# Two expert layers of a transformer: the next round's gate product is issued before a round's down product, and token transposes move ahead of the hidden-state transpose

## The diff under test

Only the list of steps changes. Seven things move in each expert layer: gates 1, 3, 5 and 7 go in front of downs 0, 2, 4 and 6 (and so of downs 8, 9 and 10 where those follow), and lift 2 goes in front of turn 0. The weight stream and the copies out of PSUM follow the same list, so they take the new order. No operation is added or removed.

```diff
 STEPS = (
-    ("gate", 0), ("up", 0), ("lift", 8), ("turn", 0), ("lift", 2), ("down", 0),
-    ("gate", 1), ("up", 1), ("lift", 3), ("turn", 1), ("gate", 8), ("down", 1),
-    ("gate", 2), ("up", 8), ("up", 2), ("lift", 9), ("turn", 2), ("turn", 8), ("down", 2), ("down", 8),
-    ("gate", 3), ("up", 3), ("lift", 4), ("turn", 3), ("gate", 9), ("down", 3),
-    ("gate", 4), ("up", 9), ("up", 4), ("lift", 5), ("turn", 4), ("turn", 9), ("down", 4), ("down", 9),
-    ("gate", 5), ("lift", 10), ("up", 5), ("lift", 6), ("turn", 5), ("gate", 10), ("down", 5),
-    ("gate", 6), ("up", 6), ("lift", 7), ("up", 10), ("turn", 6), ("turn", 10), ("down", 6), ("down", 10),
-    ("gate", 7), ("up", 7), ("spread", 0), ("turn", 7), ("down", 7))
+    ("gate", 0), ("up", 0), ("lift", 8), ("lift", 2), ("turn", 0), ("gate", 1), ("down", 0),
+    ("up", 1), ("lift", 3), ("turn", 1), ("gate", 8), ("down", 1),
+    ("gate", 2), ("up", 8), ("up", 2), ("lift", 9), ("turn", 2), ("turn", 8), ("gate", 3), ("down", 2), ("down", 8),
+    ("up", 3), ("lift", 4), ("turn", 3), ("gate", 9), ("down", 3),
+    ("gate", 4), ("up", 9), ("up", 4), ("lift", 5), ("turn", 4), ("turn", 9), ("gate", 5), ("down", 4), ("down", 9),
+    ("lift", 10), ("up", 5), ("lift", 6), ("turn", 5), ("gate", 10), ("down", 5),
+    ("gate", 6), ("up", 6), ("lift", 7), ("up", 10), ("turn", 6), ("turn", 10), ("gate", 7), ("down", 6), ("down", 10),
+    ("up", 7), ("spread", 0), ("turn", 7), ("down", 7))
```

## The computation

```python
def hierarchical_moe(hin, w_group, b_group, w_router, b_router, w_gate, w_up, w_down):
    ...
    flat_idx = g_idx * EXPERTS_PER_GROUP + e_idx      # two of 16 experts for each token
    gates = jnp.sum(jax.nn.one_hot(flat_idx, N_EXPERTS, dtype=jnp.float32)
                    * (g_w * e_w)[..., None], axis=1)
    y = jnp.zeros((b * s, d), jnp.float32)
    for e in range(N_EXPERTS):
        hid = jax.nn.silu(xt @ w_gate[e]) * (xt @ w_up[e])   # 1024 -> 512
        y = y + gates[:, e:e + 1] * (hid @ w_down[e]).astype(jnp.float32)   # 512 -> 1024
    return y.astype(hin.dtype).reshape(b, s, d)
```

## Baseline

| what | value |
|---|---|
| time, median of 3 runs (lowest to highest) | 2588.06 us (2581.13 to 2588.6) |
| the profiled execution | 2590.36 us, span 2588.7 us |
| TensorE (PE) busy | 2422.8 us, 94% of the span |
| VectorE, ScalarE, GpSimd busy | 892.1, 485.8, 65.5 us |
| DMA | 567.62 MB, mean 219 GB/s |
| granted TensorE clock, mean | 0.97 of full speed |
| chain that ended last | PE 82%, DMA 10%, VectorE 4% of the span |

### One profiled run, no edit

One profiled execution on the slowest core, in us unless ns is written; L12 is line 12 of the kernel. 1 busy time (PEld: TensorE's weight loads), 2 busy tenths in 40 slices (PEclk: granted clock), 3 DMA queues, 4 the chain that ended last, 5 costly groups with the idle time before them and its releaser, 6 DMA issues.

```text
span 2588.7 us, 27742 instructions
## 1 busy us (share of the span) xinstructions
PE 2422.8 (94%) x10954; PEld 1575.2 (61%) x10954; DVE 892.1 (34%) x2178; ACT 485.8 (19%) x1111; POOL 65.5 (3%) x107
## 2 busy tenths in 40 slices
PE   7999999989999999999999999999889879988986
PEld 5688547767864776874686874667323338742333
DVE  1425661453465232465333465322200017220001
ACT  2320002233100222100223100222111122311111
POOL 1000000000000000000000010000000000000000
PEclk9989999789999999999999999999999999999999
DMA  9427543312764423674433684342899894379986
GB/s 364 182 102 277 224 163 149 118 45 100 262 255 162 163 98 115 229 274 162 163 131 106 236 332 162 135 177 94 357 361 355 351 373 164 114 318 422 368 346 260
DMA packets 68049, 567.62 MB, mean 219 GB/s; under 512 B 7241, under 2 KB 9602, under 8 KB 20306
## 3 DMA queue, kind: packets, MB, share of 16 engines
q1 hardware_dynamic: 47232, 470.87, 47.5%
q0 software_dynamic: 15696, 83.24, 8.4%
q10 hardware_dynamic: 4994, 11.74, 1.2%
HBM read 688.99 MB, written 26.45 MB: 276 GB/s over the span
## 4 chain that ended last, share of the span: by engine, by line
PE 82%; DMA 10%; DVE 4%; ACT 1%; issue 1%; SPq 0%; POOL 0%; POOLq 0%; ACTq 0%; DVEq 0%
PE work L465 65%; PE acc L465 15%; DMA weight_ring<-in_stream 5%; DMA big<-expert_rows,row_index 1%; DMA ada_ring<-in_stream 1%; PE acc L519 1%; DMA bias<-in_stream 1%; PE work L519 1%; DMA expert_rows<-oT 1%; DMA bias<-bias_copies 1%; DMA bias_copies<-bias_rows 0%; DMA bias_rows<-att 0%; DVE att L2191 0%; DVE att L2045 0%; DVE oT L1888 0%
## 5 line engine op out<-in xcount | busy, mean ns | idle before, releaser
L465 PE MATMUL work<-hT,weight_ring 128*128 128x256 f32 x3264 | 712.3, 380 | 4.5 <-DVE att L2039 2.2
L465 PEld LDWEIGHTS work<-hT,weight_ring 128*128 128x128 f32 x3264 | 619.4, 190 | 92.5 <-issue 9.0
L465 PE MATMUL work<-weight_ring,big 128*64 128x512 f32 (+1 forms) x1232 | 287.1, 610 | 33.0 <-DMA weight_ring<-in_stream 22.3
L465 PE MATMUL work<-weight_ring,att 128*64 128x512 f32 (+2 forms) x688 | 207.9, 596 | 2.5 <-DMA weight_ring<-in_stream 1.5
L465 PEld LDWEIGHTS work<-weight_ring,big 128*64 128x64 f32 (+1 forms) x1232 | 86.2, 128 | 170.4 <-issue 170.3
L1445 ACT ACTIVATE big<-work 128x512 f32<-128x512 f32 (+1 forms) x125 | 72.2, 596 | 579.0 <-PE work L465 406.3
L465 PE MATMUL work<-weight_ring,hT 128*128 128x512 f32 x288 | 132.0, 611 | 16.0 <-DMA weight_ring<-in_stream 10.3
L465 PE MATMUL work<-oT,weight_ring 128*128 128x256 f32 x640 | 146.2, 388 | 0.0
L2552 DVE TENSOR_TENSOR big<-work,big 128x512 f32<-128x512 f32 x16 | 11.1, 692 | 390.8 <-PE work L465 390.8
L465 PEld LDWEIGHTS work<-weight_ring,att 128*64 128x64 f32 (+2 forms) x688 | 66.4, 139 | 117.5 <-issue 102.9
L465 PEld LDWEIGHTS work<-oT,weight_ring 128*128 128x128 f32 x640 | 123.7, 195 | 19.3 <-issue 2.2
(11 more groups left out here) (327 smaller groups left out, 2615.5 us busy)
## 6 DMA issues: line engine op xcount, KB each, us to landing
weight_ring<-in_stream SPq DMA_DIRECT2D x120, 2048.0 KB
weight_ring<-in_stream SPq DMA_DIRECT2D x226, 1024.0 KB, 8.0
ada_ring<-in_stream SPq DMA_DIRECT2D x56, 1024.0 KB
bias<-in_stream SPq DMA_DIRECT2D x56, 1024.0 KB
ada_ring<-in_ada_stream POOLq DMA_DIRECT2D x48, 1024.0 KB, 6.8
expert_rows<-oT POOLq DMA_DIRECT2D x20, 512.0 KB, 8.5
hT<-token_rows ACTq DMA_DIRECT2D x18, 512.0 KB, 7.8
token_rows<-bias POOLq DMA_DIRECT2D x11, 512.0 KB, 16.7
```

The costliest lines, as they stand in the source:

```text
L465: return pe.matmul(o, a, b, start=start, stop=stop, skip_group_check=True)
```

## Expected

TensorE and the weight stream were taken as nearly balanced, with down, write and gather chained at a layer's end. Ends 1 to 2 us earlier each plus 2 us hidden gave about -4 us: 2584 us, 8 in 10 between 2571 and 2599.

## Measured

Change in run time: -0.62%.

The changed kernel takes 2565.43 us (median of 20 runs, 2558.96 to 2589.79) against 2585.84 us of the kernel before, run beside it (20 runs, 2568.39 to 2594.95). The ratio is 0.9938, 95% interval 0.9916 to 0.9960: 16 us faster, between 10 and 22 us. The profiled execution has a span of 2567.0 us. (The diff moves five steps in each layer, the four gates and lift 2, and not seven as the text on the change says.)

The account below looks back on a forecast made before the run.

Parts of the forecast that it names:

- What the order was said to hide: Expert layers: latency between up, turn and down, hidden directly by the new order, under 1 us a layer, 2 us in all.
- Gate 7 into the chain, the gather out of the weight stream's way: Layer's end: gate 7 before down 6 adds 14 us over two layers; the gather then competes with up 7 and down 7 alone.
- the sum of a layer's end: Write and gather, 24.4 us together, shorten by 8 to 9 us against gate 7's roughly 7; end 1 to 2 us earlier.
- The early gates 1, 3 and 5 as even: Expert layers: weights asked for one product sooner, against a less even order of products; even, give or take 4 us a layer.

## Looking back

### Why the prediction was wrong

- **What decided the outcome.** The main cause is that the last gather of each expert layer no longer shares the DMA queues with weights. It took 6.50 and 6.28 us instead of 17.23 and 15.89 us. The layers' ends (from the last copy of down 10 to the transposes of the gathered rows) became 20.3 us shorter, the rounds ahead of them 9.9 us longer, and the two layers together 10.4 us shorter. The timed runs agree: each comes with its mean granted TensorE clock, and among runs at 0.975 to 0.978 of full speed the changed kernel took 2564.6 us (median of 13 runs) and the kernel before 2573.9 us (16 of its runs beside the experiments), 9.3 us apart. What is left of the 16 us of the ratio goes with the clock (last point).
- **What the order was said to hide.** The prediction put the hidden waits between up, turn and down at 2 us in all. That holds: these waits were 0.9 us in each layer's rounds and 0.4 us after the change, and moving lift 2 alone left the two layers at 585.6 us, as they were.
- **Gate 7 into the chain, the gather out of the weight stream's way.** This mechanism was right. With gate 7 alone moved, the last gathers took 6.42 and 6.54 us, the layers' ends shrank by 20.4 us together, and the rounds grew by 14.2 us, as much as the 14 us predicted for gate 7: 6.3 us net and a ratio of 0.9968. Two runs show that the gather is long because weights stream beside it. In the old order, with nearly all of down 7's weights not loaded, it took 7.8 and 7.2 us, and the two layers were 12.5 us shorter. In the new order, with the next stage's weights loading at once, it took 25.31 us in the first layer, and the kernel was as slow as before (ratio 0.9992). In gathers of 6.28, 15.89 and 25.31 us all queues together moved 2.0, 6.1 and 10.4 MB, that is 316 to 411 GB/s, so the length goes with the bytes that move beside the gather's own 2 MB.
- **The failed step: the sum of a layer's end.** It was said that the gather would still compete with the weights of up 7 and down 7, that the write of down 10's rows and the last gather would shorten by 8 to 9 us together, that gate 7 costs 7 us, and that a layer ends 1 to 2 us earlier. But after the change hardly any weights were left beside the last gather, 0.02 to 0.03 MB against 4.0 to 4.3 MB before. So the ends shrank by 10.5 and 9.9 us, all in the gather; the write stayed at 8.2 to 8.7 us. That is about 3 us more over two layers than the term was given.
- **The early gates 1, 3 and 5 as even, give or take 4 us a layer.** The measured size lies within that margin, but the sum had them at nothing, and they brought about 4 us: with only gate 7 put back to its old place, the layers were 3.9 us shorter than before, nearly all of it in the first, and with only gate 7 moved they were 4.1 us longer than with the whole change. Two kernels with almost the same order (before, and lift 2 alone) differ by 1.4 us in the first layer's rounds, so little of this is sure. With these two terms the layers gained 10.4 us and not 4 us.
- **A term that was not in the sum.** The layers' 10.4 us alone would have brought the 2588.06 us to about 2578 us, inside the predicted range; the ratio says 16 us and the medians are 20.4 us apart. The rest goes with TensorE's clock, which the prediction took as the same before and after. Within each of the two kernels the time falls by about 2.5 us for each 0.001 of mean granted clock, and 15 of the 20 timed runs of the changed kernel were at 0.974 or above, against 18 of 58 runs of the kernel before (those beside the experiments; its 20 runs beside the change have no clock with them). In the profiled executions the difference lies in a stretch in the second dense layer, which no kernel here touches: it took 216.6 us before and 202.5 us after, as TensorE's clock stood at half for some 40 us of it or not. Four of eight profiled kernels had the long form, the unchanged one, the one with gate 7 alone, the one with lift 2 alone and the one with the next loads early. That the timed runs differ in the same place is argued and not shown, since only profiled executions show where the clock was low. Whether the change makes the short form more frequent, and how, stays open.

The Trainium skill, page "DMA: Bandwidth & Descriptors", section "Queues, rings and completion order", says that each DMA engine serves the queues that have work for it in turn, packet by packet. The traces agree in kind, with 6.0 to 7.0 us for the gather beside a weight stream that has run dry and 15.8 to 25.3 us beside a full one; the write of the rows, 8.05 to 8.73 us in the chains of seven kernels, shows no such difference, as weights were still streaming beside it (in the second layer 3.0 MB of them before the change and 2.9 MB after).

### What to carry to other kernels

Where a stage ends in a short chain of transfers that everything waits for, look at what else is in the DMA queues at that time: work moved ahead of the chain lengthens it by its own time, but takes its loads out of the chain's way, and here the second was worth more (with gate 7 alone moved, 20.4 us against 14.2 us). Price the transfer without that company, from a run or a stretch where it has none, and not by a share of its length. And where the gain looked for is below one per cent, compare the changed stages in the traces and the timed runs of equal granted clock as well as the medians, since an untouched stage can move by as much (14.1 us here).

### What the runs showed of the hardware that was not expected

TensorE's clock can stay at half for tens of microseconds in which it is fully busy. In the unchanged stretch of the kernel before (windows of 10 us: length, busy PE, PEld, DVE, ACT, POOL with counts, clock, DMA share, GB/s):

```profile
480.00:490.00 10.00, 6.35 (x45) 4.49 (x43) 9.63 (x31) 2.73 (x10) 0.00 (x0) 1.00 0.00 1
490.00:500.00 10.00, 7.20 (x35) 5.44 (x35) 6.49 (x20) 5.95 (x21) 0.00 (x0) 0.53 0.01 2
500.00:510.00 10.00, 10.00 (x49) 10.00 (x48) 2.40 (x9) 3.15 (x9) 0.00 (x0) 0.50 0.57 210
510.00:520.00 10.00, 10.00 (x49) 10.00 (x48) 0.00 (x0) 0.00 (x0) 0.00 (x0) 0.50 0.57 210
520.00:530.00 10.00, 10.00 (x49) 8.53 (x49) 0.00 (x0) 2.02 (x3) 0.00 (x0) 0.50 0.01 2
530.00:540.00 10.00, 8.49 (x50) 6.62 (x49) 6.77 (x20) 5.72 (x21) 0.00 (x0) 0.92 0.34 113
```

and of the changed kernel, which issues the same work there:

```profile
480.00:490.00 10.00, 6.89 (x47) 4.98 (x45) 9.66 (x31) 2.74 (x10) 0.00 (x0) 1.00 0.00 1
490.00:500.00 10.00, 6.69 (x41) 4.93 (x42) 7.10 (x21) 5.72 (x21) 0.00 (x0) 0.66 0.03 8
500.00:510.00 10.00, 10.00 (x92) 10.00 (x91) 2.27 (x8) 3.15 (x9) 0.00 (x0) 1.00 0.82 288
```

In both TensorE had been busy for 13.6 of the 20 us from 480 us on, and both fell to the lower of the two levels (1.2 GHz of 2.4). One came back by 500 us and got 92 matmuls done in the next 10 us, the other did 49 and came back only after 530 us. The Trainium skill, page "TensorE: Matmul & The Clock Gate", section "What's actually happening", says that activity releases the throttle; in this trace 30 us at 10.00 of 10.00 us busy had not released it.

The same clock takes back a little of the gain: with gate 7 early, TensorE waits up to 5.9 us for the gathered rows, and their transposes then run at half clock, 421 ns each against 272 ns before (medians of 32).
